# Two residual blocks on eight cores: the first block's split steps as three passes of 194 columns into one half bank

## The chip, the cores and the metric

One Trainium2 chip, all 8 of its cores, one launch. Each core computes 64 of the 512 tokens and recomputes what it needs of the tokens before them. The metric is the device time in microseconds (us) of the slowest core.

## What is computed

Two transformer blocks in sequence on x (512 tokens x 1024), in float32. The first one, which the change touches:

```
h = rms_norm(x, norm1_g);  q, k, v, u = split(h @ w_in)
a = neighbourhood_attention(rms_norm(q), rms_norm(k), v, rpb)
p = multiscale_pool(u, w_pool, pool_scale)
x = x + concat(a, p) @ w_out
h2 = rms_norm(x, norm2_g)
x = x + (silu(h2 @ w_gate) * (h2 @ w_up)) @ w_down
```

w_gate and w_up are 1024 x 2816, w_down is 2816 x 1024. The second block (sliding-window attention, a convolution branch, a gated feed-forward part with a convolution, a last norm) follows on the result and is untouched.

## The kernel before

Each core works on a window of 194 tokens (WIN: its 64 and a halo of 130); the u part takes 210 columns (WPAD). Features lie on the 128 partitions, so a product is a sum over 128x128 weight blocks. The weights come as one stream of panels of 16 blocks (1 MB), SyncE loading them into a ring of slots.

In the first block a product is made more exact by splitting: each weight panel is cut into a high part w_hi (ScalarE, `high_part`, L1168, rounded to float32r) and the rest w_lo (VectorE, `low_words`, L1490; a part of some panels on GpSimd, L538), and each activation into x[:, 0] (high) and x[:, 1] (low). One step of a product (`split_step`, L609) needs w_hi by high, w_hi by low and w_lo by high. Before, it is two matmuls with the weight block as the loaded operand: w_hi against both parts side by side, 388 columns wide (L613), and w_lo against the high part, 194 columns wide (L614). The first 194 columns of the PSUM bank get w_hi by high and w_lo by high; the next 194 get w_hi by low. So a tile comes out in two halves that have to be added.

That adding is done by two engines. ScalarE copies the second half to SBUF (`second_half`, L1239: the array `low`; L1249 for one bank, L1247 for the two banks of a gate and up pair). VectorE adds: `take_halves` (L1549) for the query and u tiles, an add (L1554) and a multiply by the norm's factor (L1556); `residual` (L1660) for the tiles of w_out and w_down, an add of x (L1665) and an add of `low` (L1667); in the feed-forward loop an add for both banks (L1691, after which `taken` frees the banks) and a multiply by the factor (L1693, after which ScalarE's Silu may start).

The order on TensorE: the keys (L667, here the activation is the loaded operand and the weights stream, 512 columns), the 4 query tiles of 8 steps (L699), then values (L694) and 32 u steps (L751) between the attention's units, the 8 tiles of w_out ("out1", 64 steps, operands `mix1`), 22 pairs of w_gate and w_up ("ffn1", `hidden_steps`, L851, 352 steps, operands `h1s`; pairs 0 and 1 are interleaved around the norm's statistic, L648), 8 tiles of w_down ("down1", 176 steps, operands `g1`), then the second block in plain float32 (L597 on). In out1 and before, tile n+4 may start when VectorE has taken tile n (`open_tile`, L588; four banks); an ffn1 pair has two of these four banks. ScalarE and VectorE take the tiles in the same order, and between two of them each prepares the panel that comes three panels later (`prepare`), for which the tile that last used its place must be done. SyncE's loads wait for w_lo of the panel that lay in the slot.

Of the kernel before, what the change touches and what calls it, by code (L numbers as in the profile page):

```python
# [23 lines left out]
ALU = mybir.AluOpType  # L24
ACT = mybir.ActivationFunctionType
# [3 lines left out]
P = 128  # L29
# [3 lines left out]
KC = D // P  # L33
# [4 lines left out]
WIN = OWN + HALO  # L38
# [6 lines left out]
PAD = 8  # L45
WPAD = WIN + 2 * PAD
# [21 lines left out]
def offsets(parts):  # L68

    first, at = {}, 0  # L70
    for name, n in parts:
# [15 lines left out]
TILE, TILES = offsets([("k", 4), ("q", 4), ("v", 4), ("u0", 1), ("heads0", 1), ("u1", 1), ("heads1", 1), ("u2", 1),  # L87
                   ("u3", 1), ("heads2", 1), ("pool", 4), ("heads3", 1), ("out1", KC), ("ffn1", FC), ("down1", KC), ("k2", 1),
                   ("v2", 1)])
# [11 lines left out]
U_TILE, PV_TILE = ([TILE[f"{kind}{i}"] for i in range(4)] for kind in ("u", "heads"))  # L101
# [14 lines left out]
V_AT, U_AT = ([u for u, steps in enumerate(BESIDE) for of, _, k in steps if of == kind and k == KC - 1] for kind in "vu")  # L116
# [27 lines left out]
AHEAD = (C2, F2)  # L144
PAIR_BANKS, PAIR_TURNED = ((0, 1), (2, 3)), ((4, 5), (6, 7))

HALVES = {n: i for i, n in enumerate([*range(TILE["q"], TILE["v"]), *U_TILE, *range(TILE["out1"], TILE["k2"])])}

PREP = {n: [] for n in range(TILE["k2"])}
for _i in range(FIRST["q"] // PER_PANEL, SPLIT1 - PARTS):
# [75 lines left out]
def two_blocks(nc):  # L228
# [22 lines left out]
    def sb(name, shape, dt=F32, on=es):  # L251
        return on.enter_context(nc.sbuf_tensor(name, shape, dt))

    def sem(name):
        return es.enter_context(nc.semaphore(name))
# [7 lines left out]
    rs = sb("rs", [P, T])  # L263
    rs_w = sb("rs_w", [P, WPAD])
    rs_col = sb("rs_col", [P, COLUMNS])
    q_raw = sb("q_raw", [P, 4, WIN])
# [23 lines left out]
    mats = sb("mats", [P, 4, P])  # L290
    real = sb("real", [P, C2])
    mask2 = sb("mask2", [P, WIN])
    low = sb("low", [P, 2, 2, WPAD])

    splitting = ExitStack()
    w_hi = sb("w_hi", [P, PARTS, PANEL], F32R, on=splitting)
# [10 lines left out]
    u_in = sb("u_in", [P, 4, WPAD], on=mixing)  # L307
# [19 lines left out]
    x1 = sb("x1", [P, KC, WIN])  # L327
# [7 lines left out]
    q2, k2, v2 = sb("q2", [P, 4, Q2]), sb("k2", [P, 2, WIN]), sb("v2", [P, 2, P])  # L335
# [37 lines left out]
    mm_done, taken = sem("mm_done"), sem("taken")  # L373
# [6 lines left out]
    hi_done, lo_first, lo_rest = sem("hi_done"), sem("lo_first"), sem("lo_rest")  # L380
    mix_hi, h_hi, g_hi = sem("mix_hi"), sem("h_hi"), sem("g_hi")
    h_lo = sem("h_lo")
    low_ready = sem("low_ready")
    f_scaled, f_prod = sem("f_scaled"), sem("f_prod")
    silu_done, g_ready = sem("silu_done"), sem("g_ready")
    biased, k2_ready, conv_ready = sem("biased"), sem("k2_ready"), sem("conv_ready")
    quad_step, quad_made, quad_taken, quad_turned = (sem(n) for n in ("quad_step", "quad_made", "quad_taken", "quad_turned"))
# [36 lines left out]
    def bank(n):  # L424
        return ps[:, BANK_OF[n], :]

    def banks(n, c):

        return ps[:, BANK_OF[n]:BANK_OF[n] + 2, c]
# [2 lines left out]

        return ap.bitcast(F32)

    HIGH, LOW = slice(0, WIN), slice(WIN, 2 * WIN)

    def adds_before(norm):

# [2 lines left out]
    def both(ap, n):  # L441

        return ap.unsqueeze(1).broadcast_to([P, n, ap.shape[-1]])
# [15 lines left out]
    with es, nc.Block() as block:  # L459
# [120 lines left out]
        def _(pe):  # L580
# [28 lines left out]
            def split_step(out, first, x, i, start, stop):  # L609

                slot, c = parts(first, i, True)
                n = x.shape[-1]
                pe.matmul(out[:, 0:2 * n], w_hi[:, slot, c], x, start=start, stop=False)  # L613
                return pe.matmul(out[:, 0:n], w_lo[:, slot, c], x[:, 0, :], start=False, stop=stop)  # L614

            def split_product(out, first, operands, waits={}, order=None):
# [209 lines left out]
            for t, g in enumerate(GROUPS):  # L826
                n = TILE["pool"] + t
# [64 lines left out]
            for i, c in enumerate((slice(0, P), slice(P, WIN))):  # L892
                out = bank(TILE["v2"])[0:c.stop - c.start, i * P:(i + 1) * P]
# [249 lines left out]
        def _(act):  # L1143
# [26 lines left out]
            def prepare(n, pieces=(0, 1)):  # L1170

                for i in PREP[n]:
                    for piece in pieces:
                        high_part(i, piece)
# [3 lines left out]
            for k in range(KC):  # L1178
# [4 lines left out]
                if k == 0:  # L1183
                    c = FIRST_PARTS[0]
# [51 lines left out]
                act.wait_ge(taken, TILE["q"] + i + 1)  # L1236
                act.activation(sq[:, i % 2, 0:WIN], q_raw[:, i, :], ACT.Square).then_inc(q_squared, 1)

            def second_half(n):  # L1239

                t = HALVES[n]
                act.wait_ge(mm_done, n + 1)
                if t >= 2:
                    act.wait_ge(taken, [m for m in HALVES if HALVES[m] == t - 2][0] + 1)
                w = WPAD if n in U_TILE else WIN
                if TILE["ffn1"] <= n < TILE["down1"]:
                    act.activation(low[:, t % 2, :, 0:w], banks(n, LOW), ACT.Copy).then_inc(low_ready, 1)  # L1247
                else:
                    act.activation(low[:, t % 2, 0, 0:w], bank(n)[:, w:2 * w], ACT.Copy).then_inc(low_ready, 1)  # L1249

            act.wait_ge(xw_landed, 16)
            for k in range(KC):
                gain(hws[:, k, 0, :], xw[:, k, :], "norm1", k).then_inc(hw_hi, 1)
# [12 lines left out]
            high_part(4, 1)  # L1266
            act.wait_ge(spread, 1)
            act.activation(rs_w[:, :], ps[:, STAT_BANK, 0:WPAD], ACT.Copy).then_inc(rs_ready, 1)
            for i in range(4):
                second_half(TILE["q"] + i)  # L1270
                if i >= 2:
                    prepare(TILE["q"] + i - 1)
            for a in range(4):
                act.wait_ge(k_turned, a + 1)
                gain(k1[:, a, :], ps[:, S_BANK + a % 2, :], "k", 0).then_inc(k_normed, 1)
# [33 lines left out]
            for u in range(UNITS + LAG):  # L1309
                if u < UNITS:  # L1310
                    exps(u, unit1(u)[2], probs1, read, exped)
                if u >= LAG:
                    copy1(u - LAG)
                if u - 1 in U_AT:
                    second_half(U_TILE[U_AT.index(u - 1)])
                if u - 1 in PV_AT:
                    attention_high(PV_AT.index(u - 1))
                if u in SPLIT_AT:
                    high_part(*SPLIT_AT[u])
# [10 lines left out]
                square(name, m, x[:, m, :])  # L1330

            for m in range(KC + 1):
                if m < KC:
                    second_half(TILE["out1"] + m)
                if m:
                    norm_chunk("norm2", TILE["out1"] + m - 1, m - 1, x1, h1s[:, m - 1, 0, :], h_hi)
                if m < KC - 1:
                    prepare(TILE["out1"] + m)
            prepare(TILE["out1"] + KC - 1)
            norm_root("norm2", rs[:, 0:WIN], 0)  # L1340
            for f in range(FC):
                second_half(TILE["ffn1"] + f)
                prepare(TILE["ffn1"] + f, [0])
                act.wait_ge(f_scaled, f + 1)
                act.activation(f_in[:, f % 2, 0, :], f_in[:, f % 2, 0, :], ACT.Silu).then_inc(silu_done, 1)
                prepare(TILE["ffn1"] + f, [1])
                act.wait_ge(f_prod, f + 1)
                act.activation(g1[:, f, 0, :], f_in[:, f % 2, 1, :], ACT.Copy).then_inc(g_hi, 1)
            for m in range(KC + 1):
                if m < KC:  # L1350
                    second_half(TILE["down1"] + m)
                    prepare(TILE["down1"] + m)
                if m:
                    norm_chunk("mix", TILE["down1"] + m - 1, m - 1, x1, h1[:, m - 1, :], h_ready)
# [93 lines left out]
        def _(dve):  # L1448
# [60 lines left out]
            def prepare(n):  # L1509

                for i in PREP[n]:
                    low_part(i)
# [33 lines left out]
                dve.tensor_tensor(k, k, k_factor[:, i, :].unsqueeze(2).broadcast_to([P, HEADS, HD]), ALU.mult)\  # L1546
                    .then_inc(k_scaled, 1)

            def take_halves(out, n, factors):  # L1549

                dve.wait_ge(mm_done, n + 1)
                dve.wait_ge(low_ready, HALVES[n] + 1)
                w = factors.shape[-1]
                step(dve.tensor_tensor(out, bank(n)[:, 0:w], low[:, HALVES[n] % 2, 0, 0:w], ALU.add))  # L1554
                step.wait()
                dve.tensor_tensor(out, out, factors, ALU.mult).then_inc(taken, 1)  # L1556
                dve.wait_ge(taken, n + 1)

            def take_queries(i):
                take_halves(q_raw[:, i, :], TILE["q"] + i, rs_w[:, PAD:PAD + WIN])  # L1560

            def take_u(g):
                take_halves(u_in[:, g, :], U_TILE[g], rs_w[:, :])

            def norm_queries(i):

# [93 lines left out]
            def residual(kind, m, x):  # L1660

                n = TILE[kind] + m
                o = made(kind, m)
                dve.wait_ge(low_ready, HALVES[n] + 1)
                step(dve.tensor_tensor(x1[:, m, :], o[:, HIGH], x, ALU.add))  # L1665
                step.wait()
                dve.tensor_tensor(x1[:, m, :], x1[:, m, :], low[:, HALVES[n] % 2, 0, 0:WIN], ALU.add)\  # L1667
                    .then_inc(taken, 1)
                dve.wait_ge(taken, n + 1)


# [12 lines left out]
            for f in range(FC):  # L1684
                n = TILE["ffn1"] + f
                x = f_in[:, f % 2, :, :]
                dve.wait_ge(mm_done, n + 1)
                dve.wait_ge(low_ready, HALVES[n] + 1)
                if f >= 2:
                    dve.wait_ge(g_ready, f - 1)  # L1690
                dve.tensor_tensor(x, banks(n, HIGH), low[:, HALVES[n] % 2, :, 0:WIN], ALU.add).then_inc(taken, 1)  # L1691
                dve.wait_ge(taken, n + 1)
                dve.tensor_tensor(x, x, both(rs[:, 0:WIN], 2), ALU.mult).then_inc(f_scaled, 1)  # L1693
                for i in PREP[n]:
                    low_first(i)
                dve.wait_ge(silu_done, f + 1)
                dve.tensor_tensor(x[:, 1, :], x[:, 0, :], x[:, 1, :], ALU.mult).then_inc(f_prod, 1)
                for i in PREP[n]:
                    low_rest(i)
                dve.wait_ge(g_hi, f + 1)  # L1700
                dve.tensor_tensor(g1[:, f, 1, :], x[:, 1, :], bits(g1[:, f, 0, :]), ALU.subtract).then_inc(g_ready, 1)
# [291 lines left out]
```

## Time and profile before

| what | us |
|---|---|
| runs, median (lowest to highest) of 3 | 483.22 (476.98 to 483.61) |
| the profiled execution, its time | 476.59 |
| its span, first to last instruction of the slowest core (core 1) | 474.8 |
| spans of the 8 cores | 470.1 to 474.8 |

The profile is of one execution on its slowest core; what lies outside of the span is 1.8 us. A matmul has two records: its weight load (engine PEld) and its stream (engine PE). Their durations overlap each other and the ends are modelled, so this text uses the distances between starts. Times in the rows count from the span's start. PEclk is the granted clock of TensorE, 1.00 for 2.4 GHz and 0.50 for 1.2 GHz.

### The profile page before, as it was taken

How to read it: one execution, taken by the hardware profiler on the slowest of the kernel's cores; microseconds unless marked ns; L12 is line 12 of the kernel's file. 1: busy time of each engine (PE TensorE's matmuls, PEld its weight loads, DVE VectorE, ACT ScalarE, POOL GpSimd, SP SyncE). 2: the span in 40 equal slices, each digit the busy share in tenths (PEclk: the TensorE clock that was granted, in tenths of full speed). 3: DMA queues.
4: the chain of work that ended last, by engine and by line, in shares of the span. 5: the costliest groups of instructions: out<-in, count | busy, mean ns of one | idle time of the engine just before them, and what ended most of it. 6: DMA issues, size and time to landing. Idle time of an engine off the chain costs nothing.

```text
span 474.8 us, 7243 instructions; the slowest of 8 cores (470.1 to 474.8 us)
## 1 busy us (share of the span) xinstructions
PE 441.9 (93%) x2826; PEld 315.2 (66%) x2826; DVE 268.7 (57%) x530; ACT 218.6 (46%) x425; POOL 42.2 (9%) x39
## 2 busy tenths in 40 slices
PE   1996989998958999999999999999999999999994
PEld 1886857777958999999999999823224333333531
DVE  1687877596593998888885665301353123333320
ACT  3689643576474867676663644301333023111210
POOL 0322420077400000000000000000000000000000
PEclk9997899998988999999999999999999999999998
DMA  7986240432799779766655375599999999999960
GB/s 188 354 268 218 100 167 0 123 113 89 233 315 336 268 262 319 262 237 213 246 197 211 138 271 215 197 337 337 344 342 351 341 346 322 324 344 346 335 232 22
DMA packets 18093, 117.11 MB, mean 247 GB/s; under 512 B 2439, under 2 KB 3017, under 8 KB 4681
## 3 DMA queue, kind: packets, MB, share of 16 engines
q1 hardware_dynamic: 18061, 116.66, 72.2%
q8 instruction: 22, 0.36, 0.3%
q14 instruction: 10, 0.08, 0.1%
HBM read 116.39 MB, written 0.26 MB: 246 GB/s over the span
## 4 chain that ended last, share of the span: by engine, by line
PE 79%; DVE 8%; ACT 6%; DMA 2%; issue 2%; SPq 1%; DVEq 0%; ACTq 0%
PE ps L613 25%; PE ps L900 17%; PE ps L614 11%; PE ps L904 9%; PE ps L694 4%; PE ps L1133 4%; DMA ring<-weights 2%; DVE w_lo L1490 2%; ACT w_hi L1168 2%; PE ps L908 2%; PE ps L794 1%; PE ps L771 1%; DVE sum_sq L1473 1%; SPq L492 1%; PE ps L780 1%
## 5 line engine op out<-in xcount | busy, mean ns | idle before, releaser
L613 PE MATMUL ps<-h1s,w_hi 128*128 128x388 f32 x352 | 106.3, 372 | 6.3 <-DVE x L1667 4.9
L614 PE MATMUL ps<-h1s,w_lo 128*128 128x194 f32 x352 | 90.6, 257 | 0.0
L613 PEld LDWEIGHTS ps<-h1s,w_hi 128*128 128x128 f32 x352 | 68.1, 193 | 6.7 <-DVE x L1667 5.1
L614 PEld LDWEIGHTS ps<-h1s,w_lo 128*128 128x128 f32 x352 | 69.0, 196 | 0.0
L1490 DVE TENSOR_TENSOR w_lo<-ring,w_hi 128x1152 fp32r<-128x1152 f32 (+2 forms) x38 | 48.7, 1292 | 5.6 <-ACT w_hi L1168 5.4
L1168 ACT ACTIVATE w_hi<-ring 128x896 fp32r<-128x896 f32 (+2 forms) x50 | 50.9, 1043 | 1.3 <-DMA ring<-weights 1.2
L613 PE MATMUL ps<-g,w_hi 128*128 128x388 f32 x176 | 50.9, 362 | 0.0
L1490 DVE TENSOR_TENSOR w_lo<-late_ring,w_hi 128x1152 fp32r<-128x1152 f32 (+1 forms) x40 | 48.1, 1220 | 1.7 <-ACT w_hi L1168 1.7
L614 PE MATMUL ps<-g,w_lo 128*128 128x194 f32 x176 | 44.3, 252 | 0.0
L1168 ACT ACTIVATE w_hi<-late_ring 128x1152 fp32r<-128x1152 f32 (+1 forms) x40 | 41.2, 1050 | 0.0
L538 POOL TENSOR_TENSOR w_lo<-ring,w_hi 128x896 fp32r<-128x896 f32 x12 | 28.1, 2345 | 82.0 <-ACT w_hi L1168 81.9
L614 PEld LDWEIGHTS ps<-g,w_lo 128*128 128x128 f32 x176 | 33.6, 191 | 0.0
L613 PEld LDWEIGHTS ps<-g,w_hi 128*128 128x128 f32 x176 | 33.1, 188 | 0.0
L667 PE MATMUL ps<-w_hi,hks 128*128 128x512 f32 x64 | 21.8, 418 | 10.0 <-DVE w_lo L1524 10.0
L1292 ACT ACTIVATE probs<-probs,neg_max 96x384 f32<-96x384 f32 (+2 forms) x24 | 13.5, 564 | 26.7 <-DVE neg_max L1612 26.7
L613 PE MATMUL ps<-hws,w_hi 128*128 128x388 f32 (+1 forms) x64 | 23.5, 420 | 0.0
L1249 ACT ACTIVATE low<-ps 128x194 f32<-128x194 f32 (+1 forms) x24 | 7.7, 328 | 33.8 <-PE ps L614 29.5
L694 PE MATMUL ps<-w_hi,hks 128*128 128x512 f32 x64 | 23.0, 413 | 0.0
L667 PEld LDWEIGHTS ps<-w_hi,hks 128*128 128x128 f32 x64 | 12.8, 200 | 13.1 <-DVE w_lo L1524 10.0
L1809 DVE COPY f_in<-ps 128x8 f32<-128x8 f32 (+1 forms) x12 | 1.4, 161 | 34.9 <-PE ps L908 34.9
L613 PE MATMUL ps<-mix,w_hi 128*128 128x388 f32 x64 | 19.7, 375 | 0.0
L1691 DVE TENSOR_TENSOR f_in<-ps,low 128x388 f32<-128x388 f32 x22 | 12.3, 561 | 12.0 <-PE ps L614 12.0
(244 smaller groups left out, 745.7 us busy)
## 6 DMA issues: line engine op xcount, KB each, us to landing
late_ring<-weights SPq DMA_DIRECT2D x40, 1024.0 KB, 10.9
ring<-weights SPq DMA_DIRECT2D x36, 1024.0 KB, 8.0
more_ring<-weights SPq DMA_DIRECT2D x23, 1024.0 KB, 22.9
last_slot<-weights SPq DMA_DIRECT2D x3, 1024.0 KB, 23.1
xk<-x_keys SPq DMA_DIRECT2D x3, 512.0 KB, 9.5
quad_tok<-quad_bias SPq DMA_DIRECT2D x1, 1536.0 KB, 11.2
bias<-rel_bias SPq DMA_DIRECT2D x1, 1470.0 KB
bias_late<-rel_bias SPq DMA_DIRECT2D x1, 882.0 KB
```

Source lines behind the costliest of these rows:

```text
L538: pool.tensor_tensor(w_lo[:, i % PARTS, c], of_panel(i)[:, c], bits(w_hi[:, i % PARTS, c]), ALU.subtract).then_inc(lo_rest, 1)
L613: pe.matmul(out[:, 0:2 * n], w_hi[:, slot, c], x, start=start, stop=False)
L614: return pe.matmul(out[:, 0:n], w_lo[:, slot, c], x[:, 0, :], start=False, stop=stop)
L667: ins = pe.matmul(bank(TILE["k"] + i), hks[:, k, e, t], w[:, slot, c], start=k == 0 and j == 0, stop=k == KC - 1 and j == 2)
L694: ins = pe.matmul(bank(n), hks[:, k, e, t], w[:, slot, c], start=k == 0 and j == 0, stop=k == KC - 1 and j == 2)
L900: return pe.matmul(ps[i * OWN:(i + 1) * OWN, b, 0:w.shape[-1]], x, w, start=start, stop=stop)
L904: return pe.matmul(ps[i * QUARTER:(i + 1) * QUARTER, b, 0:w.shape[-1]], x, w, start=start, stop=stop)
L1133: ins = pe.matmul(half_of_output(half), g2[:, f, :], weight(FIRST["down2"] + KC * f + 4 * half, 4), start=False, stop=f == FC - 1)
L1168: act.activation(w_hi[:, i % PARTS, c], of_panel(i)[:, c], ACT.Copy).then_inc(hi_done, 1)
L1292: act.activation(p, p, ACT.Exp, scale=-1.0, bias=neg_max[0:n, u % 4:u % 4 + 1], accum_out=exp_sum[0:n, u % 4:u % 4 + 1]).then_inc(done, 1)
L1490: return dve.tensor_tensor(w_lo[:, i % PARTS, c], of_panel(i)[:, c], bits(w_hi[:, i % PARTS, c]), ALU.subtract)
L1691: dve.tensor_tensor(x, banks(n, HIGH), low[:, HALVES[n] % 2, :, 0:WIN], ALU.add).then_inc(taken, 1)
```

## The change

`split_step` issues three matmuls of 194 (or 210) columns that all accumulate into the first half of the bank: w_hi by high, w_hi by low, w_lo by high. The second half isn't written any more, so `second_half`, the array `low` and its semaphore go, and with them VectorE's extra add in the query and u tiles, in `residual` and in the feed-forward loop. There the multiply by the factor now reads PSUM and signals `taken`, and ScalarE's Silu waits for `taken` instead of `f_scaled`.

```diff
@@ split_step
-                pe.matmul(out[:, 0:2 * n], w_hi[:, slot, c], x, start=start, stop=False)
+                pe.matmul(out[:, 0:n], w_hi[:, slot, c], x[:, 0, :], start=start, stop=False)
+                pe.matmul(out[:, 0:n], w_hi[:, slot, c], x[:, 1, :], start=False, stop=False)
                 return pe.matmul(out[:, 0:n], w_lo[:, slot, c], x[:, 0, :], start=False, stop=stop)
@@ ScalarE
-            def second_half(n):
-                t = HALVES[n]
-                act.wait_ge(mm_done, n + 1)
...
-                    act.activation(low[:, t % 2, 0, 0:w], bank(n)[:, w:2 * w], ACT.Copy).then_inc(low_ready, 1)
-            for i in range(4):
-                second_half(TILE["q"] + i)
-                if i >= 2:
-                    prepare(TILE["q"] + i - 1)
+            for i in range(2, 4):
+                prepare(TILE["q"] + i - 1)
...
-                if u - 1 in U_AT:
-                    second_half(U_TILE[U_AT.index(u - 1)])
...
-                if m < KC:
-                    second_half(TILE["out1"] + m)
...
             for f in range(FC):
-                second_half(TILE["ffn1"] + f)
                 prepare(TILE["ffn1"] + f, [0])
-                act.wait_ge(f_scaled, f + 1)
+                act.wait_ge(taken, TILE["ffn1"] + f + 1)
...
-                    second_half(TILE["down1"] + m)
@@ VectorE
-            def take_halves(out, n, factors):
+            def take_scaled(out, n, factors):
                 dve.wait_ge(mm_done, n + 1)
-                dve.wait_ge(low_ready, HALVES[n] + 1)
                 w = factors.shape[-1]
-                step(dve.tensor_tensor(out, bank(n)[:, 0:w], low[:, HALVES[n] % 2, 0, 0:w], ALU.add))
-                step.wait()
-                dve.tensor_tensor(out, out, factors, ALU.mult).then_inc(taken, 1)
+                dve.tensor_tensor(out, bank(n)[:, 0:w], factors, ALU.mult).then_inc(taken, 1)
...
-                dve.wait_ge(low_ready, HALVES[n] + 1)
-                step(dve.tensor_tensor(x1[:, m, :], o[:, HIGH], x, ALU.add))
-                step.wait()
-                dve.tensor_tensor(x1[:, m, :], x1[:, m, :], low[:, HALVES[n] % 2, 0, 0:WIN], ALU.add)\
-                    .then_inc(taken, 1)
+                dve.tensor_tensor(x1[:, m, :], o[:, 0:WIN], x, ALU.add).then_inc(taken, 1)
...
-                dve.wait_ge(low_ready, HALVES[n] + 1)
                 if f >= 2:
                     dve.wait_ge(g_ready, f - 1)
-                dve.tensor_tensor(x, banks(n, HIGH), low[:, HALVES[n] % 2, :, 0:WIN], ALU.add).then_inc(taken, 1)
+                dve.tensor_tensor(x, banks(n, slice(0, WIN)), both(rs[:, 0:WIN], 2), ALU.mult).then_inc(taken, 1)
                 dve.wait_ge(taken, n + 1)
-                dve.tensor_tensor(x, x, both(rs[:, 0:WIN], 2), ALU.mult).then_inc(f_scaled, 1)
```

## Rows read from the trace of the kernel before

**Rows 1.** The page: engines busy, and TensorE over 40 slices with its clock

```profile
PE 441.9 (93%) x2826; PEld 315.2 (66%) x2826; DVE 268.7 (57%) x530; ACT 218.6 (46%) x425; POOL 42.2 (9%) x39
...
PEclk9997899998988999999999999999999999999998
```

**Rows 2.** The page: the chain that ended last, by line

```profile
PE ps L613 25%; PE ps L900 17%; PE ps L614 11%; PE ps L904 9%; PE ps L694 4%; PE ps L1133 4%; DMA ring<-weights 2%; DVE w_lo L1490 2%; ACT w_hi L1168 2%; PE ps L908 2%; PE ps L794 1%; PE ps L771 1%; DVE sum_sq L1473 1%; SPq L492 1%; PE ps L780 1%
```

**Rows 3.** Stretches: length, busy PE, PEld, DVE, ACT, POOL; PEclk, DMA share, GB/s

```profile
140.00:154.20 14.20, 12.77 (x66) 12.53 (x66) 6.93 (x13) 7.04 (x11) 0.00 (x0) 0.77 1.00 338
154.20:247.80 93.60, 93.57 (x640) 93.57 (x641) 81.62 (x125) 64.62 (x104) 0.00 (x0) 1.00 0.72 254
247.90:298.70 50.80, 50.80 (x354) 50.80 (x353) 29.20 (x42) 24.22 (x40) 0.00 (x0) 1.00 0.57 207
298.90:469.00 170.10, 168.30 (x1094) 61.24 (x1093) 51.19 (x152) 38.61 (x96) 0.60 (x2) 1.00 0.91 311
```

**Rows 4.** Timeline of streams in down1: start, us, what

```profile
250.20 0.36 PE L613 MATMUL ps<-g,w_hi 128*128 128x388 f32 x1
250.40 0.26 PE L614 MATMUL ps<-g,w_lo 128*128 128x194 f32 x1
250.49 0.36 PE L613 MATMUL ps<-g,w_hi 128*128 128x388 f32 x1
```

**Rows 5.** Timeline of weight loads there

```profile
250.11 0.19 PEld L613 LDWEIGHTS ps<-g,w_hi 128*128 128x128 f32 x1
250.22 0.19 PEld L614 LDWEIGHTS ps<-g,w_lo 128*128 128x128 f32 x1
250.40 0.19 PEld L613 LDWEIGHTS ps<-g,w_hi 128*128 128x128 f32 x1
```

**Rows 6.** Seven loads back to back, each before a stream of one column

```profile
31.27 0.86 PEld L708 LDWEIGHTS ps<-mats,sum_sq 128*128 128x128 f32 x7
...
L708 PE MATMUL ps<-mats,sum_sq x8: 165/250/250, 31.3 to 32.0; 128*128 128x1 f32 x8
```

**Rows 7.** Timelines at half clock: streams and loads

```profile
142.34 0.58 PE L613 MATMUL ps<-h1s,w_hi 128*128 128x388 f32 x1
...
142.87 0.58 PE L613 MATMUL ps<-h1s,w_hi 128*128 128x388 f32 x1
...
142.18 0.33 PEld L613 LDWEIGHTS ps<-h1s,w_hi 128*128 128x128 f32 x1
142.39 0.34 PEld L614 LDWEIGHTS ps<-h1s,w_lo 128*128 128x128 f32 x1
```

**Rows 8.** Timeline of VectorE from out1 to ffn1's first pair: start, us, what

```profile
123.57 0.36 DVE L1665 TENSOR_TENSOR x<-ps,xw 128x194 f32<-128x194 f32 x1 [3.32 <-ACT low L1249]
123.96 0.36 DVE L1667 TENSOR_TENSOR x<-x,low 128x194 f32<-128x194 f32 x1
...
139.66 0.36 DVE L1667 TENSOR_TENSOR x<-x,low 128x194 f32<-128x194 f32 x1
...
153.62 0.56 DVE L1691 TENSOR_TENSOR f_in<-ps,low 128x388 f32<-128x388 f32 x1
154.21 0.56 DVE L1693 TENSOR_TENSOR f_in<-f_in,rs 128x388 f32<-128x388 f32 x1
```

**Rows 9.** Groups by form: steps of ffn1, with the idle time before them

```profile
L613 PE MATMUL ps<-h1s,w_hi 128*128 128x388 f32 x352 | 106.3, 372 | 6.3 <-DVE x L1667 4.9 <-DVE f_in L1691 1.4
```

**Rows 10.** Groups by form: loads of the values, where two products share the loaded block

```profile
L694 PEld LDWEIGHTS ps<-w_hi,hks 128*128 128x128 f32 x64 | 12.0, 188 | 4.7 <-issue 2.3
...
L694 PEld LDWEIGHTS ps<-w_lo,hks 128*128 128x128 f32 x32 | 6.0, 189 | 1.0
```

**Rows 11.** The chain in order of time: query steps, then VectorE beside the u steps

```profile
46.58 0.40 PE ps L613
...
50.36 0.38 PE ps L613
...
102.74 0.37 DVE u_in L1554
103.14 0.39 DVE u_in L1556
```

More of the change, by code:

```diff
@@ L145 @@
 PAIR_BANKS, PAIR_TURNED = ((0, 1), (2, 3)), ((4, 5), (6, 7))
-HALVES = {n: i for i, n in enumerate([*range(TILE["q"], TILE["v"]), *U_TILE, *range(TILE["out1"], TILE["k2"])])}
 PREP = {n: [] for n in range(TILE["k2"])}
@@ L292, in two_blocks @@
     mask2 = sb("mask2", [P, WIN])
-    low = sb("low", [P, 2, 2, WPAD])
     splitting = ExitStack()
@@ L382, in two_blocks @@
     h_lo = sem("h_lo")
-    low_ready = sem("low_ready")
-    f_scaled, f_prod = sem("f_scaled"), sem("f_prod")
+    f_prod = sem("f_prod")
     silu_done, g_ready = sem("silu_done"), sem("g_ready")
@@ L433, in bits @@
         return ap.bitcast(F32)
-    HIGH, LOW = slice(0, WIN), slice(WIN, 2 * WIN)
     def adds_before(norm):
@@ L1237, in query_squares @@
                 act.activation(sq[:, i % 2, 0:WIN], q_raw[:, i, :], ACT.Square).then_inc(q_squared, 1)
-            def second_half(n):
-                t = HALVES[n]
-                act.wait_ge(mm_done, n + 1)
[L1243 to L1248, printed above, removed]
-                    act.activation(low[:, t % 2, 0, 0:w], bank(n)[:, w:2 * w], ACT.Copy).then_inc(low_ready, 1)
             act.wait_ge(xw_landed, 16)
@@ L1547, in scale_keys @@
                     .then_inc(k_scaled, 1)
-            def take_halves(out, n, factors):
+            def take_scaled(out, n, factors):
                 dve.wait_ge(mm_done, n + 1)
-                dve.wait_ge(low_ready, HALVES[n] + 1)
                 w = factors.shape[-1]
-                step(dve.tensor_tensor(out, bank(n)[:, 0:w], low[:, HALVES[n] % 2, 0, 0:w], ALU.add))
-                step.wait()
-                dve.tensor_tensor(out, out, factors, ALU.mult).then_inc(taken, 1)
+                dve.tensor_tensor(out, bank(n)[:, 0:w], factors, ALU.mult).then_inc(taken, 1)
                 dve.wait_ge(taken, n + 1)
             def take_queries(i):
-                take_halves(q_raw[:, i, :], TILE["q"] + i, rs_w[:, PAD:PAD + WIN])
+                take_scaled(q_raw[:, i, :], TILE["q"] + i, rs_w[:, PAD:PAD + WIN])
             def take_u(g):
-                take_halves(u_in[:, g, :], U_TILE[g], rs_w[:, :])
+                take_scaled(u_in[:, g, :], U_TILE[g], rs_w[:, :])
             def norm_queries(i):
```

## The prediction

> **What bounds the kernel now.** I read the page first: TensorE is busy 93% of the span, no other engine above 57% [rows 1], and the chain that ended last lies on TensorE, a quarter of the span on the wide matmul of the split step and a tenth on the narrow one [rows 2]. A busy TensorE isn't yet a bound, as the ends of its records are modelled, so I went to the stretches [rows 3]. From 154.2 to 247.8 us (pairs 2 to 21 of ffn1) and from 247.9 to 298.7 us (down1) TensorE is busy all the time at full clock, VectorE 87% and 57% of it, ScalarE 69% and 48%, DMA 72% and 57%. There the steps set the time: 320 steps in 93.6 us are 292 ns each, 176 steps in 50.8 us are 289 ns. So what the change adds to a step comes through in full there, and what it takes from ScalarE and VectorE brings nothing there. The stretch from 140.0 to 154.2 is different (clock 0.77), and so is what comes before it. The second block, from 298.9 us on, is TensorE at full clock again; no instruction of it is touched.
>
> **What a step costs now.** The timeline of the streams [rows 4] shows 0.20 us from the start of the wide matmul to that of the narrow one and 0.09 us from there to the next wide one, 0.29 us together. Columns alone would be 388 + 194 = 582 at 2.4 GHz, 243 ns. The loads [rows 5] tell where the rest is. The load of w_hi starts at 250.11 and that of w_lo at 250.22, 0.11 later, though the wide stream, whose start frees the place for the next weights, started at 250.20: the load path was still busy. The next load, of w_hi at 250.40, starts together with the narrow stream. So a load takes about 0.11 us. Beside the wide stream (388 columns, 162 ns) it is hidden, beside the narrow one (194 columns, 81 ns) it isn't. Seven loads of the same shape, back to back with streams of one column between them [rows 6], say it without any stream to hide behind: (0.86 - 0.19) / 6 = 0.112 us each.
>
> **What a step costs after.** Three streams of 194 columns, each with a load of its own. Bounds: if every load hides, three narrow streams at the 0.09 us of [rows 4] are 267 ns, 22 less than now. If the 46 ns by which the step of now exceeds its columns are a fixed cost of 23 per matmul, three are 3 x (81 + 23) = 312. If the loads set the pace, 3 x 0.108 to 3 x 0.112 us are 324 to 335. I take 335: the nearest rows are loads of this very shape with nothing long between them, and a stream of 81 ns is shorter than one. Added: 335 - 289 = 46 ns a step. The column count is the same (582), so there is no gain to set against it. At half clock [rows 7] a step takes 0.53 us now and two loads start 0.21 us apart, so after the change 0.63 us.
>
> The Trainium skill, "TensorE: Matmul & The Clock Gate", Weight-path perf modes, has a rule under which it would go otherwise: a load of 128 weights whose type isn't FP32 is read in four chunks at once, up to four times as fast. If that held for float32r, the loads would hide and the step would be the 267 ns above. The 0.11 us between the two loads of [rows 5], which read float32r, is as long as that between the loads of plain float32 in [rows 6], so this case's trace speaks against it.
>
> **ffn1 and down1.** 320 steps x 46 ns = 14.8 us and 176 x 46 ns = 8.1 us, +22.9 us together. What is removed here is a ScalarE copy and a VectorE add per tile; the bank is freed after one VectorE instruction of 0.56 us as before, only without the copy ahead of it. TensorE has the other pair of banks meanwhile, for a tile of 4.7 us, so this is worth 0. Silu, w_hi and w_lo come earlier relative to the tile and were not late. SyncE's loads wait for w_lo and are only slowed with the steps; DMA has room (72% and 57%).
>
> **Before pair 2 of ffn1.** Here there are losses and gains.
> - Queries: the chain has the eight steps of a tile at half clock, the first at 46.58 and the last at 50.36 us [rows 11], then eight at full clock. 8 x 0.10 + 8 x 0.046 = +1.2 us.
> - u steps: TensorE's steps are on the chain for the first half, some 16 of them, +0.7. Then the chain is on VectorE, where each u tile costs two instructions, 102.74 and 103.14 [rows 11]; one of them goes for three of the four tiles, 3 x 0.4 = -1.2. About 18 steps from there to the third out1 tile, +0.8. Together +1.5 us when VectorE takes the first out1 tile.
> - out1, remaining 40 steps: +1.8. But TensorE isn't what is late at its end: it sits idle 4.9 us until VectorE's last add of tile 6 [rows 9], which starts at 139.66 [rows 8]. So it was done at 140.1 - 4.9 = 135.2, and after the change at 135.2 + 1.5 + 1.8 = 138.5. VectorE's queue from 123.57 to 140.02 is dense (adds, low parts of h1 and of the weights); seven of its adds go, 7 x 0.39 = 2.7 us, and it starts 1.5 later, less the 0.3 of the ScalarE copy: 140.0 + 1.2 - 2.7 = 138.5. Both arrive together, 1.5 us earlier than the 140.1 of now, and the idle time is gone.
> - Pairs 0 and 1: the granted clock falls to half around that idle time; 0.77 over 14.2 us [rows 3] is half clock for 6.5 us of it. Twenty-eight steps up to the statistic take 12 x 0.537 + 16 x 0.289 = 11.1 us, and 14.1 - 11.1 = 3.0 us is the chain statistic, root, reciprocal, VectorE's taking of the pair (the last of it L1691 [rows 8]). With no idle time ahead I take full clock: 28 x 0.335 = 9.4 us, the 3.0 unchanged, since L1691's place is taken by a multiply of the same size. That is 1.7 us less.
>
> Sum before pair 2: -1.5 - 1.7 = -3.2 us, the losses of the first two items being inside the -1.5.
>
> **The end.** From down1 on the second block follows without a gap, at its own pace. Its weights: DMA has 57% in down1, so the ring is full then as before. 0.
>
> **Sum.** 476.6 + 22.9 - 3.2 = 496.3 us, on the profiled execution's own time. The median shown, 483.22, is 6.6 us above that execution, while the lowest of the three runs, 476.98, agrees with it. As I can't tell where the runs after will fall, I put half of the distance on it: 499.6. The ratio of like with like is 496.3 / 476.6 = 1.041.
>
> **Rivals.**
> 1. The loads hide (the place is the 194-column streams, the deciding point a load under 81 ns). Step 267: 496 x -22 ns = -10.9, and before pair 2 some -5 as out1 isn't slowed: 461 us, faster by 3%. Against it stand both distances between loads [rows 5, 6]. 0.05. The rule of the Trainium skill that would have it so is the one named above ("TensorE: Matmul & The Clock Gate", Weight-path perf modes).
> 2. The second load of w_hi is left out, as the block is in place already. The step then has two loads, one of them beside 388 columns: 289 as now, and the time is 476.6 - 4.5 = 472, within 2%. Against it: in the values step, where the first two of three products share the loaded block, 64 + 32 loads stand for 96 matmuls [rows 10]; none is left out. 0.05.
> 3. A fixed cost per matmul, not the load, makes the 46 ns: step 312, 496 x 23 = 11.4, before pair 2 -3.7: 484 us, +1.6%, within 2%. For it: 0.09 us from the narrow stream's start to the wide one's is less than a load. Against it: the wide stream's 0.20 is 38 ns over its columns, the narrow one's 0.09 only 9 over its own, so the cost isn't the same for each; the surplus sits where the load is late. 0.12.
> 4. The loads set the pace, but the clock dips elsewhere or stays low in pairs 0 and 1 although the idle time is gone: the 12 steps there at 0.63 instead of 0.335 are +3.5, so 500 us or, with another dip of the same size, 503 us. 0.08.
>
> **How the numbers follow.** Forecast 0.70 (loads at 108 to 112 ns, 490 to 499 us on the profiled execution's scale: 496 x 35 ns = 17.4 less 3.6 for the lower end). About 2% is what a measurement of this kernel can tell from no change. Faster by more: rival 1, 0.05. Within: rivals 2 and 3, 0.17. Slower by more: the forecast and rival 4, 0.78. Predicted 499.6 us. The range: from 486, between rival 3 and the lower end of the loads, up to 508, rival 4's 503 with most of the 6.6 us that a run may lie higher. It leaves rivals 1 and 2 and part of 3 out.
>
> **What would show it.** In the profile after: three loads a step, 0.108 to 0.112 us apart, in ffn1 and down1; 320 steps in 107 to 109 us, 176 in 57 to 59; VectorE's and ScalarE's busy time lower there by a tile's 0.56 and 0.49 us; no idle time of some 5 us ahead of ffn1, and a clock near 1.00 from there to pair 2. Wrong it would be if the steps come at under 0.30 us, if the idle time stays, or if some engine other than TensorE ends the waits in ffn1.

## The result and the profile after

Measured: 495.84 us, median of 4 runs, against 480.10 for the kernel before, median of 4 on the same chips. The ratio of like runs is 1.039, 95% interval 1.036 to 1.042: the change makes the kernel 3.9% slower. The profiled execution after took 495.85 us, its span 494.1 (474.8 before), again on core 1. The run after at 508.2, which had a lower clock on two cores of one die, is left out of the ratio; that of the two medians, 1.033, is smaller because two of the four runs before took over 483.

The page after: engines busy, and TensorE's clock over 40 slices (compare [rows 1]), then the chain by line (compare [rows 2]).

```profile
PE 468.9 (95%) x3482; PEld 343.1 (69%) x3482; DVE 251.0 (51%) x484; ACT 202.6 (41%) x379; POOL 42.3 (9%) x39
...
PEclk9996899999999999999999999999999999999998
...
PE ps L896 16%; PE ps L608 14%; PE ps L610 13%; PE ps L609 13%; PE ps L900 8%; PE ps L690 4%; PE ps L1129 4%; DMA ring<-weights 3%; ACT w_hi L1164 2%; DVE w_lo L1466 2%; PE ps L904 2%; PE ps L767 1%; PE ps L790 1%; PE ps L776 1%; SPq L486 1%
```

656 more matmuls with 656 more loads; VectorE 17.7 and ScalarE 16.0 us less busy. The three passes are L608, L609 and L610. Their shares of the chain are alike, as every pass costs the same.

The stretches after, cut at the same events as [rows 3]: pairs 0 and 1, pairs 2 to 21, down1, the second block (length, busy PE, PEld, DVE, ACT, POOL; clock, DMA share, GB/s).

```profile
139.20:151.70 12.50, 11.29 (x98) 11.12 (x98) 6.55 (x12) 7.00 (x10) 0.00 (x0) 1.00 1.00 322
151.80:259.00 107.20, 107.20 (x960) 107.20 (x961) 72.02 (x104) 54.55 (x84) 0.00 (x0) 1.00 0.70 237
259.10:318.00 58.90, 58.90 (x530) 58.90 (x529) 26.15 (x33) 22.80 (x34) 0.00 (x0) 1.00 0.49 178
318.10:487.50 169.40, 168.35 (x1095) 61.33 (x1094) 50.96 (x151) 37.00 (x92) 0.60 (x2) 1.00 0.92 312
```

320 steps in 107.2 us and 176 in 58.9 us are 335 ns each. In pairs 2 to 21 VectorE is busy 9.6 us less than before and ScalarE 10.1 us less, and the stretch is 13.6 us longer all the same. The stretch of pairs 0 and 1 is shorter, at a clock of 1.00 instead of 0.77.

The timelines of streams and of loads in down1 after (compare [rows 4, 5]).

```profile
262.07 0.28 PE L608 MATMUL ps<-g,w_hi 128*128 128x194 f32 x1
262.18 0.28 PE L609 MATMUL ps<-g,w_hi 128*128 128x194 f32 x1
262.30 0.27 PE L610 MATMUL ps<-g,w_lo 128*128 128x194 f32 x1
262.40 0.27 PE L608 MATMUL ps<-g,w_hi 128*128 128x194 f32 x1
```

```profile
261.98 0.19 PEld L608 LDWEIGHTS ps<-g,w_hi 128*128 128x128 f32 x1
262.09 0.19 PEld L609 LDWEIGHTS ps<-g,w_hi 128*128 128x128 f32 x1
262.20 0.19 PEld L610 LDWEIGHTS ps<-g,w_lo 128*128 128x128 f32 x1
262.31 0.19 PEld L608 LDWEIGHTS ps<-g,w_hi 128*128 128x128 f32 x1
```

Each load starts 0.11 us after the one before it, w_hi twice in a row included (so rival 2's left-out load isn't seen), and the streams follow at that distance.

Steps of ffn1 with the idle time before them (compare [rows 9]), and VectorE's taking of out1's tile 6, which opens the first pair (compare [rows 8]).

```profile
L608 PE MATMUL ps<-h1s,w_hi 128*128 128x194 f32 x352 | 96.9, 275 | 1.8 <-DVE f_in L1659 1.2 <-DVE x L1637 0.6
```

```profile
138.88 0.35 DVE L1637 TENSOR_TENSOR x<-ps,xw 128x194 f32<-128x194 f32 x1
...
151.16 0.56 DVE L1659 TENSOR_TENSOR f_in<-ps,rs 128x388 f32<-128x388 f32 x1
```

The 4.9 us of idle time ahead of ffn1 have become 0.6.

### The profile page after: what moved, and what is told of

The parts are those of the page before. It is cut to its first block, busy times and chain, and to the rows that moved or that the text cites. A ratio compares the mean times of both kernels' runs of the same rounds, so it can differ in the third digit from the quotient of the medians.

```text
span 494.1 us, 8420 instructions; the slowest of 8 cores (489.7 to 494.1 us)
## 1 busy us (share of the span) xinstructions
PE 468.9 (95%) x3482; PEld 343.1 (69%) x3482; DVE 251.0 (51%) x484; ACT 202.6 (41%) x379; POOL 42.3 (9%) x39
## 4 chain that ended last, share of the span: by engine, by line
PE 81%; DVE 7%; ACT 6%; DMA 3%; issue 2%; SPq 1%; DVEq 0%; ACTq 0%
PE ps L896 16%; PE ps L608 14%; PE ps L610 13%; PE ps L609 13%; PE ps L900 8%; PE ps L690 4%; PE ps L1129 4%; DMA ring<-weights 3%; ACT w_hi L1164 2%; DVE w_lo L1466 2%; PE ps L904 2%; PE ps L767 1%; PE ps L790 1%; PE ps L776 1%; SPq L486 1%
## 5 line engine op out<-in xcount | busy, mean ns | idle before, releaser
L608 PE MATMUL ps<-h1s,w_hi 128*128 128x194 f32 x352 | 96.9, 275 | 1.8 <-DVE f_in L1659 1.2
L610 PE MATMUL ps<-h1s,w_lo 128*128 128x194 f32 x352 | 96.6, 275 | 0.0
L609 PE MATMUL ps<-h1s,w_hi 128*128 128x194 f32 x352 | 96.4, 274 | 0.0
L608 PEld LDWEIGHTS ps<-h1s,w_hi 128*128 128x128 f32 x352 | 67.6, 192 | 2.2 <-DVE f_in L1659 1.4
L610 PEld LDWEIGHTS ps<-h1s,w_lo 128*128 128x128 f32 x352 | 67.6, 192 | 0.0
L609 PEld LDWEIGHTS ps<-h1s,w_hi 128*128 128x128 f32 x352 | 67.6, 192 | 0.0
L1466 DVE TENSOR_TENSOR w_lo<-ring,w_hi 128x1152 fp32r<-128x1152 f32 (+2 forms) x38 | 51.0, 1354 | 18.6 <-ACT w_hi L1164 18.5
L1466 DVE TENSOR_TENSOR w_lo<-late_ring,w_hi 128x1152 fp32r<-128x1152 f32 (+1 forms) x40 | 48.2, 1222 | 12.4 <-ACT w_hi L1164 12.2
L610 PE MATMUL ps<-g,w_lo 128*128 128x194 f32 x176 | 48.3, 274 | 0.0
L609 PE MATMUL ps<-g,w_hi 128*128 128x194 f32 x176 | 48.3, 274 | 0.0
L608 PE MATMUL ps<-g,w_hi 128*128 128x194 f32 x176 | 48.3, 274 | 0.0
L532 POOL TENSOR_TENSOR w_lo<-ring,w_hi 128x896 fp32r<-128x896 f32 x12 | 29.1, 2430 | 85.0 <-ACT w_hi L1164 84.9
L608 PEld LDWEIGHTS ps<-g,w_hi 128*128 128x128 f32 x176 | 33.8, 192 | 0.0
L609 PEld LDWEIGHTS ps<-g,w_hi 128*128 128x128 f32 x176 | 33.8, 192 | 0.0
L610 PEld LDWEIGHTS ps<-g,w_lo 128*128 128x128 f32 x176 | 33.8, 192 | 0.0
L1659 DVE TENSOR_TENSOR f_in<-ps,rs 128x388 f32<-128x388 f32 x22 | 12.4, 562 | 21.5 <-PE ps L610 21.4
## 6 DMA issues: line engine op xcount, KB each, us to landing
quad_tok<-quad_bias SPq DMA_DIRECT2D x1, 1536.0 KB, 11.2
```

Source lines behind the costliest of these rows:

```text
L532: pool.tensor_tensor(w_lo[:, i % PARTS, c], of_panel(i)[:, c], bits(w_hi[:, i % PARTS, c]), ALU.subtract).then_inc(lo_rest, 1)
L608: pe.matmul(out[:, 0:n], w_hi[:, slot, c], x[:, 0, :], start=start, stop=False)
L609: pe.matmul(out[:, 0:n], w_hi[:, slot, c], x[:, 1, :], start=False, stop=False)
L1466: return dve.tensor_tensor(w_lo[:, i % PARTS, c], of_panel(i)[:, c], bits(w_hi[:, i % PARTS, c]), ALU.subtract)
```

## Experiments

The theory: a load of a 128x128 block takes about 0.11 us, and wherever the stream beside it is shorter, the load sets the pace. Its rivals: a cost per matmul together with the columns; passes that wait for each other as they add into the same columns; and, on the other side, that the removed copies and adds helped the steps too.

**TensorE's part and the other engines' part, each alone.** The first kernel puts the wide matmul back into the changed kernel, and nothing reads its second half.

```diff
@@ split_step of the changed kernel
-                pe.matmul(out[:, 0:n], w_hi[:, slot, c], x[:, 0, :], start=start, stop=False)
-                pe.matmul(out[:, 0:n], w_hi[:, slot, c], x[:, 1, :], start=False, stop=False)
+                pe.matmul(out[:, 0:2 * n], w_hi[:, slot, c], x, start=start, stop=False)
```

> The changed kernel with the old wide matmul: w_hi against both parts, 388 columns, then w_lo, 194 columns; nothing reads the second half, so the product of w_hi with the low part is left out of the result. It is the engines' part of the change alone: two loads a step, no copies and no second adds. Load theory (a load of 128x128 takes 108 to 112 ns and sets the step where the stream beside it is shorter): steps of ffn1 and down1 at 289 to 292 ns as before, idle time ahead of ffn1 gone, so 469 to 472 us, 1 to 1.5% under the kernel before. Rival (the removed copies and adds also slowed the steps of ffn1 and down1): under 465 us. Rival (accumulating in place, not the third load, costs the time after the change): cannot be told here, see the next.

Measured: 473.19 us, ratio 0.993 (0.990 to 0.995). Its pairs 2 to 21 and down1:

```profile
150.40:244.00 93.60, 93.57 (x640) 93.57 (x641) 71.94 (x104) 54.58 (x84) 0.00 (x0) 1.00 0.77 268
244.10:294.90 50.80, 50.80 (x354) 50.80 (x353) 26.12 (x33) 22.81 (x34) 0.00 (x0) 1.00 0.58 207
```

The lengths are those of [rows 3] to a tenth of a microsecond, with VectorE and ScalarE as little busy as in the changed kernel. So the copies and adds cost these stretches nothing. The gain was smaller than the 469 to 472 us expected, and the idle time ahead of ffn1, expected gone, stayed at 2.6 us.

The second kernel is the kernel before with three passes, but w_hi by low still goes to the second half, and copies and adds stay.

```diff
@@ split_step of the kernel before
-                pe.matmul(out[:, 0:2 * n], w_hi[:, slot, c], x, start=start, stop=False)
+                pe.matmul(out[:, 0:n], w_hi[:, slot, c], x[:, 0, :], start=start, stop=False)
+                pe.matmul(out[:, n:2 * n], w_hi[:, slot, c], x[:, 1, :], start=False, stop=False)
```

> The kernel before with three passes of 194 columns but still two halves: w_hi by low goes to the second half of the bank, and the copies and adds stay. It is TensorE's part of the change alone. Load theory: 335 ns a step in ffn1 and down1, loads 108 to 112 ns apart, and no gain ahead of ffn1: 498 to 503 us, slower than the changed kernel by 2 to 7 us. Rival (three passes into the same columns, each waiting for the one before it, make the step longer, not the loads): steps near 289 to 312 ns and 477 to 488 us, since two of the passes no longer share columns.

Measured: 499.95 us, ratio 1.050 (1.047 to 1.054). Its pairs 2 to 21 and down1:

```profile
155.30:262.60 107.30, 107.26 (x960) 107.26 (x961) 81.97 (x125) 64.59 (x104) 0.00 (x0) 1.00 0.60 216
262.70:321.50 58.80, 58.80 (x529) 58.80 (x529) 29.15 (x41) 24.20 (x40) 0.00 (x0) 1.00 0.51 180
```

Again 335 ns a step, though neighbouring passes here mostly write different columns. Adding in place isn't what costs; that rival falls.

**Fewer columns, same loads.** The second pass of the changed kernel is cut to 64 columns: 130 columns, 54 ns at 2.4 GHz, less in each step.

```diff
@@ split_step of the changed kernel
-                pe.matmul(out[:, 0:n], w_hi[:, slot, c], x[:, 1, :], start=False, stop=False)
+                pe.matmul(out[:, 0:64], w_hi[:, slot, c], x[:, 1, 0:64], start=False, stop=False)
```

> The changed kernel with the second pass (w_hi by low) cut from 194 to 64 columns, so two thirds of that product are left out. A stream of 64 columns is 27 ns at full clock, 54 less. Load theory: the step stays at 335 ns and the time within 1% of the changed kernel, 493 to 497 us. Rival (columns and a fixed cost per matmul set the step): 335 - 54 = 281 ns a step, 496 x 54 ns = 27 us less, 467 to 471 us.

Measured: 650.46 us, ratio 1.364 (1.360 to 1.368). Neither expectation held: with less work the kernel became 31% slower than the changed one. Its stretches of pairs 0 and 1, then pairs 2 to 21:

```profile
143.00:155.40 12.40, 11.25 (x98) 11.08 (x98) 6.48 (x11) 6.96 (x10) 0.00 (x0) 1.00 0.99 334
155.50:358.20 202.70, 202.70 (x960) 202.70 (x961) 72.06 (x104) 54.38 (x84) 0.00 (x0) 0.51 0.37 130
```

The granted clock is 0.51 in pairs 2 to 21, where a step takes 633 ns. At full clock, in pairs 0 and 1, the stretch is as long as in the changed kernel (12.4 and 12.5 us). Two other executions say the same of the whole kernel: in each, one core kept a mean clock of 0.99 and ended at 491 us, where the cores of the changed kernel end at 489 to 494, while the other seven took 644 us or more. So the theory's step holds, and the run has a second cause in it. To part them, the same cut in one stage at a time; first in down1 only.

```diff
@@ split_step of the changed kernel
+                some = 64 if first >= FIRST["down1"] else n
-                pe.matmul(out[:, 0:n], w_hi[:, slot, c], x[:, 1, :], start=False, stop=False)
+                pe.matmul(out[:, 0:some], w_hi[:, slot, c], x[:, 1, 0:some], start=False, stop=False)
```

> The changed kernel with the second pass cut to 64 columns in down1 only, the 176 steps in which nothing makes TensorE wait; two thirds of that product in down1 are left out. If the narrow streams are what brought TensorE to half clock in the run with 64 columns everywhere, the clock falls in down1 or behind it, and steps there that run at full clock stay at 335 ns: 510 us or more. If it was the idle time of 1.2 us ahead of pair 2, which this kernel has as the changed kernel has it, the clock stays full and the time is 493 to 497 us.

Measured: 494.50 us, ratio 1.038 (1.035 to 1.042), the changed kernel's. The expectation that narrow streams in down1 would bring half clock missed; the one on the step is borne out. The time is that of the other branch, by which the idle time ahead of pair 2 was the cause, but it doesn't show that cause. Down1, and its streams and loads:

```profile
256.50:315.40 58.90, 58.90 (x530) 58.90 (x530) 26.14 (x33) 22.82 (x34) 0.00 (x0) 1.00 0.49 179
```

```profile
269.91 0.27 PE L608 MATMUL ps<-g,w_hi 128*128 128x194 f32 x1
270.02 0.21 PE L610 MATMUL ps<-g,w_hi 128*128 128x64 f32 x1
270.07 0.34 PE L611 MATMUL ps<-g,w_lo 128*128 128x194 f32 x1
270.25 0.27 PE L608 MATMUL ps<-g,w_hi 128*128 128x194 f32 x1
```

```profile
269.82 0.19 PEld L608 LDWEIGHTS ps<-g,w_hi 128*128 128x128 f32 x1
269.93 0.19 PEld L610 LDWEIGHTS ps<-g,w_hi 128*128 128x128 f32 x1
270.04 0.19 PEld L611 LDWEIGHTS ps<-g,w_lo 128*128 128x128 f32 x1
270.16 0.19 PEld L608 LDWEIGHTS ps<-g,w_hi 128*128 128x128 f32 x1
```

The stretch is 58.9 us with 130 columns fewer in each of 176 steps; by columns it would be 9.5 us shorter. The record of the third stream starts 0.05 us after the narrow one's and is longer (0.34 instead of 0.27), as if it waited for its load; the loads keep their 0.11.

**Half a load, same columns.** The second pass loads 64 of the 128 columns of the block and writes 64 partitions, still streaming 194 columns.

```diff
@@ split_step of the changed kernel
-                pe.matmul(out[:, 0:n], w_hi[:, slot, c], x[:, 1, :], start=False, stop=False)
+                pe.matmul(out[0:64, 0:n], w_hi[:, slot, c.start:c.start + 64], x[:, 1, :], start=False, stop=False)
```

> The changed kernel with the second pass loading only 64 of the 128 columns of the w_hi block and writing 64 partitions, still 194 columns streamed: half of the product of w_hi with the low part is left out. Load theory: loads of 112, 56 and 112 ns; beside the short one the stream of 81 to 89 ns sets the pace, so a step is 112 + 112 + 89 = 313 ns, 22 less than in the changed kernel, and 496 x 22 ns = 11 us: 483 to 487 us. Rival (a fixed cost per matmul and the columns set the step, not the load): step unchanged at 335 ns, 494 to 497 us.

Measured: 483.89 us, ratio 1.016 (1.013 to 1.018). Pairs 2 to 21 and down1, then the loads:

```profile
150.60:251.50 100.90, 100.89 (x961) 100.89 (x961) 72.03 (x104) 54.56 (x84) 0.00 (x0) 1.00 0.71 251
251.50:306.90 55.40, 55.40 (x530) 55.40 (x529) 26.14 (x33) 22.82 (x34) 0.00 (x0) 1.00 0.53 191
```

```profile
200.06 0.19 PEld L608 LDWEIGHTS ps<-h1s,w_hi 128*128 128x128 f32 x1
200.17 0.14 PEld L609 LDWEIGHTS ps<-h1s,w_hi 128*64 128x64 f32 x1
200.26 0.19 PEld L610 LDWEIGHTS ps<-h1s,w_lo 128*128 128x128 f32 x1
200.38 0.19 PEld L608 LDWEIGHTS ps<-h1s,w_hi 128*128 128x128 f32 x1
```

315 ns a step in both, 20 less than in the changed kernel; 313 was expected. The half load frees the path after 0.09 us, the length of the stream beside it. The same columns and the same count of matmuls with a shorter load are faster: the rival with a fixed cost per matmul falls here and in down1 above. The half load also writes only 64 partitions, 64 x 194 values in place of 128 x 194; that this is what helps is unlikely, as the cut in down1 wrote fewer still, 128 x 64, and gained nothing.

**Where half clock came from.** The cut to 64 columns in ffn1 only (the condition is that `first` lies in ffn1), and in the queries, u and out1 only (that it lies ahead of ffn1).

> The changed kernel with the second pass cut to 64 columns in ffn1 only; two thirds of that product in ffn1 are left out. Load theory: at full clock its 320 steps from pair 2 on take 107 us as in the changed kernel. If the narrow streams in ffn1 are what brings half clock, it falls there and the time is 600 us or more; if it needs the narrow streams ahead of ffn1 too, the clock stays full and the time is 493 to 497 us.

> The changed kernel with the second pass cut to 64 columns in the queries, the u steps and out1 only; two thirds of that product there are left out. If narrow streams ahead of ffn1 are enough for half clock, it falls at about 154 us as it did with 64 columns everywhere and the time is 550 us or more; otherwise 493 to 500 us.

The cut in ffn1: 593.6 and 603.2 us. In the profiled execution (603.2) six of the eight cores have half clock through ffn1; in the other execution three cores ended at 590 to 592 us and five at 490 to 492. Two cores of the same die in the profiled one, core 6 (span 489.8 us) and core 4 (592.1 us), pairs 2 to 21:

```profile
147.50:254.80 107.30, 107.25 (x960) 107.25 (x961) 72.03 (x104) 54.63 (x84) 0.00 (x0) 1.00 0.64 229
...
150.60:354.10 203.50, 203.50 (x960) 203.50 (x961) 72.10 (x104) 54.43 (x84) 0.00 (x0) 0.50 0.36 128
```

On core 6 the clock stays full and the 320 steps take the 107.3 us of the changed kernel, with 130 columns fewer in each; on core 4 it is half for the whole stretch. The cut ahead of ffn1: the profiled execution took 499.3 us, and its clock stays full in ffn1 on all eight cores. The other execution took 576.1 us: the four cores of one die ended at 569 to 574 us with a mean clock of 0.81 to 0.83, the other four at 494 to 497. No trace of it is kept, so whether the narrow streams lowered the clock there is open. What the traces show is that narrow streams in ffn1 can bring half clock there without those ahead of it, though not on every core, and that in down1 they did not. What makes the difference stays open; ffn1 has 1.2 us of idle time ahead of pair 2 and down1 has none, and what the narrow streams do in ffn1 without that idle time was not tried.

**Three passes only where TensorE isn't the bound.** In out1 the end waits for VectorE [rows 8, 9]. One kernel has three passes and the single add in out1 only; another has them in u too, where VectorE's multiply then reads PSUM. The queries, ffn1 and down1 keep the halves.

```diff
@@ split_step of the kernel before; the second kernel begins at FIRST["u"]
+                if FIRST["out1"] <= first < FIRST["ffn1"]:
+                    pe.matmul(out[:, 0:n], w_hi[:, slot, c], x[:, 0, :], start=start, stop=False)
+                    pe.matmul(out[:, 0:n], w_hi[:, slot, c], x[:, 1, :], start=False, stop=False)
+                    return pe.matmul(out[:, 0:n], w_lo[:, slot, c], x[:, 0, :], start=False, stop=stop)
@@ residual
+                if kind == "out1":
+                    dve.tensor_tensor(x1[:, m, :], o[:, HIGH], x, ALU.add).then_inc(taken, 1)
+                    dve.wait_ge(taken, n + 1)
+                    return
@@ ScalarE
-                if m < KC:
-                    second_half(TILE["out1"] + m)
```

> The kernel before with three passes in place only for the 64 steps of out1, whose end waits for VectorE; halves everywhere else. Load theory with the idle time as the cause of the half clock: out1 64 x 46 ns = 2.9 us longer on TensorE, VectorE's queue 2.7 shorter, idle time ahead of ffn1 under 1 us, pairs 0 and 1 at full clock, pair 2 starts 3 to 5 us earlier, steps after it as before: 471 to 474 us, 0.5 to 1% faster than the kernel before. Rival (the half clock there does not hang on the idle time): pair 2 at most 2 us earlier, 474.5 to 477 us.

> The kernel before with three passes in place for the u steps and out1, halves for the queries, ffn1 and down1. Load theory: beside the run with out1 alone, 32 u steps cost up to 1.5 us more on TensorE and 1.2 us of VectorE's adds go where the chain lies on VectorE: the same time within 1 us, 471.5 to 474 us, ratio 0.990 to 0.994 to the kernel before. Rival (VectorE's adds of u are off the path): 1 to 1.5 us slower than with out1 alone.

Measured: 472.87 us, ratio 0.992 (0.990 to 0.994), and 471.02 us, ratio 0.989 (0.987 to 0.991). Both lie below both kernels, though by no more than 1.1% of the kernel before. Their intervals overlap, so the times don't settle what u adds; 471.02 lies just under the range expected for it. The traces say more: from the first u step to VectorE's first add of out1 it takes 33.5 us on all eight cores with three passes in u. With out1 alone it takes 34.1 on two cores and 35.5 to 36.2 on six, the six being those with a spell of half clock in it. With out1 alone: idle time ahead of ffn1, and the stretches of pairs 0 and 1 and of pairs 2 to 21.

```profile
L617 PE MATMUL ps<-h1s,w_hi 128*128 128x388 f32 x352 | 103.3, 364 | 2.0 <-DVE f_in L1697 1.4 <-DVE x L1667 0.7
```

```profile
139.70:150.90 11.20, 9.82 (x66) 9.58 (x66) 6.52 (x12) 7.03 (x11) 0.00 (x0) 1.00 1.01 337
150.90:244.50 93.60, 93.60 (x640) 93.60 (x641) 81.63 (x125) 64.62 (x104) 0.00 (x0) 1.00 0.79 273
```

Pairs 0 and 1 take 11.2 us at full clock where [rows 3] have 14.2 at 0.77, and the steps after them are as before. The idle time and the half clock go together over the kernels: 4.9 us and 0.77 before, 2.9 and 0.79 with three passes apart, 2.6 and 0.87 with the wide matmul and no adds, 0.6 to 0.7 and 1.00 in the changed kernel and with out1 alone. Pairs 0 and 1 with three passes apart, then with the wide matmul and no adds:

```profile
139.80:155.30 15.50, 14.32 (x98) 14.15 (x98) 6.90 (x12) 7.01 (x11) 0.00 (x0) 0.79 0.99 338
```

```profile
137.60:150.40 12.80, 11.42 (x66) 11.18 (x66) 6.54 (x11) 7.03 (x10) 0.00 (x0) 0.87 0.99 330
```

These are each run's slowest core. With the wide matmul and no adds the idle time is 2.6 us on all eight cores, but the clock falls around it on four of them only; with three passes apart (2.9) and before (4.9) it falls on all eight, with the half load (1.5) on none. So the idle time is the likely cause, but it doesn't settle the clock of each core.

## Why the prediction held, and where a step missed

- **The step.** 335 ns was predicted, 335 measured in ffn1 and down1. That the loads set it was argued from seven one-column streams [rows 6]; it is now shown from both sides, by fewer columns that change nothing and a smaller load that shortens the step. The Trainium skill, "TensorE: Matmul & The Clock Gate", LDWEIGHTS, has the time of a load go with the columns of the loaded block, an estimate of 128 / 1.2 = 107 ns for 128 of them; the loads here are 0.11 us apart, and half the columns took at most 0.09. Rival 1 didn't come. The Trainium skill's rule on fast loads (same page, Weight-path perf modes), named beside it, holds for types other than FP32. The kernel has w_hi and w_lo as float32r, but the trace names what their loads read f32, as it does for the loads of plain float32 [rows 5, 6]; so whether the rule's condition is met isn't shown, and the equal 0.11 us, which the prediction took as evidence against the rule, doesn't test it.
- **ffn1.** +14.8 us was predicted, +13.6 measured (107.2 against 93.6). This term was mis-sized: it took 289 ns as the step of now, down1's, although the stretch of ffn1 showed 292 in the same rows. 320 x 43 ns = 13.7. A stage's step is to be priced from that stage's own rows.
- **down1.** +8.1 predicted, +8.1 measured (58.9 against 50.8).
- **Before pair 2.** -3.2 predicted, -2.4 measured on core 1 (151.8 against 154.2). That it came near is in part luck, as four items missed against each other.
  - The weights that the chain waits for first landed 1.3 us later (20.2 against 18.9 us into the span), and the third query tile began that much later (47.88 against 46.58). No edit touches this; the prediction had nothing for it.
  - The queries cost more than the +1.2: the chain's stretch from their third tile to the values went from 46.58 to 53.26 before to 47.88 to 56.37 after, +1.8, as half clock lasted into the fourth tile. Other cores fared differently: on cores 3 and 4 the clock was full all through the queries.
  - out1's end: from VectorE's first add of out1 to ffn1's first step it was to be 3.0 less and is 1.8 less (16.5 us before, 14.7 after). The prediction took VectorE's queue there as dense, so that every add removed shortens it; the chain after spends 4.1 of the 14.7 us on ScalarE's w_hi.
  - The u steps: from the first of them to VectorE's first add of out1 it was to be +0.3 and became -1.9 (88.2 to 123.6 before, 91.1 to 124.6 after). A spell of half clock about 110 us into the kernel, which the prediction doesn't have, is gone. Before, this stretch took 35.0 to 35.4 us on the five cores with such a spell and 33.9 to 34.0 on the three without; after, it takes 33.4 to 33.5 on all eight, none of them with a spell. So the spell is 1.0 to 1.4 us of it, and without it the stretch is still some 0.5 shorter instead of 0.3 longer.

Ten microseconds of the trace before, then after:

```profile
105.00:115.00 10.00, 7.67 (x59) 6.79 (x58) 6.88 (x18) 4.79 (x15) 7.17 (x12) 0.83 0.32 106
```

```profile
105.00:115.00 10.00, 8.78 (x87) 7.71 (x87) 8.43 (x22) 5.86 (x17) 9.20 (x12) 1.00 0.31 105
```

- **Idle time and clock ahead of pair 2.** As predicted: 4.9 us became 0.6, the clock 1.00, pairs 0 and 1 took 12.5 us (12.4 predicted).
- **No gain from freeing ScalarE and VectorE in ffn1 and down1.** Shown: the wide matmul without copies and adds has the stretches of before.
- **The end.** The second block takes 175.9 us from its first matmul to the span's end in both (298.9 to 474.8, 318.2 to 494.1).
- **Sum.** +19.7 on 476.6 gave 496.3 us and a ratio of 1.041; measured 495.85 and 1.039. The sum is closer than its terms: ffn1 was put 1.2 us too high and the stretch before pair 2 0.8 too low. The 3.3 us put on top for the scatter of the runs were not needed: three of the four runs after lie at 495.7 to 495.9.

## What to carry to other kernels

Count loads as well as columns: a matmul of n columns whose load takes longer than its stream costs the load, so cutting one wide matmul into two with the same weights added 43 to 46 ns a step here without one column more. Work taken off other engines was worth something here only in the stages whose end waits for them, so try such a trade stage by stage: three passes in u and out1 alone brought 1.1%, everywhere they cost 3.9%. And look for spells of half clock in every stage that an edit shifts, as a gap filled or opened can matter as much as the work.

## What was not expected

Less streaming made the kernel much slower: with the second pass cut from 194 to 64 columns everywhere the clock was 0.51 from 155.5 to 358.2 us, though TensorE was never idle there, and stayed at half through down1; the time rose from 495.8 to 650.5 us. At half clock a step took 633 ns against 335, and the loads stood 0.21 us apart instead of 0.11. It didn't take every core: with the cut in ffn1 alone, cores of one die differed in one execution, 489.8 and 592.1 us. With streams of 194 or 388 columns the clock was full from pair 2 on in the profiles of before, of after and of the experiments that kept them in ffn1.
